# Hybrid decoder trunk in float32, one core: issuing an expert's last down unit and the next expert's first units spread out instead of in one row

**Profile.** One profiled execution on the slowest core, in us unless ns is written; L12 is line 12 of the kernel. 1 busy time (PEld: TensorE's weight loads), 2 busy tenths in 40 slices (PEclk: granted clock), 3 DMA queues, 4 the chain that ended last, 5 costly groups with the idle time before them and its releaser, 6 DMA issues.

```text
span 1300.1 us, 18404 instructions
## 1 busy us (share of the span) xinstructions
PE 1248.1 (96%) x6242; PEld 1041.8 (80%) x6242; DVE 969.6 (75%) x945; ACT 813.6 (63%) x789; POOL 96.0 (7%) x126
## 2 busy tenths in 40 slices
PE   8998999999899989999999999999999999999995
PEld 7997778888689978888787787788787787787884
DVE  5756655544554567989889889889889889889885
ACT  4375343444346545777777677777677677677773
POOL 5100100000110102000000000000000000000000
PEclk9999999999999989999999999999999999999998
DMA  9732255567454326999999999999999999999991
GB/s 323 261 114 97 76 173 190 194 191 248 154 166 130 98 81 241 367 367 340 355 369 368 354 370 368 354 371 368 354 371 368 354 371 368 354 371 368 360 365 73
DMA packets 269034, 362.88 MB, mean 279 GB/s; under 512 B 12100, under 2 KB 231236, under 8 KB 268996
## 3 DMA queue, kind: packets, MB, share of 16 engines
q1 hardware_dynamic: 264820, 347.19, 79.3%
q0 software_dynamic: 4176, 15.21, 3.9%
HBM read 354.49 MB, written 7.86 MB: 279 GB/s over the span
## 4 chain that ended last, share of the span: by engine, by line
PE 52%; SPq 27%; DMA 6%; DVE 5%; issue 4%; ACT 4%; POOL 0%; ACTq 0%; DVEq 0%; POOLq 0%
SPq L382 20%; PE psum L1468 15%; PE psum L1470 15%; PE psum L1469 15%; SPq L388 7%; DMA raw<-in_moe_w_up 5%; ACT w_high L616 2%; DVE w_low L959 2%; PE psum L1707 1%; PE psum L1495 1%; PE psum L1598 1%; DMA gain<-in_mix_norm 1%; PE psum L1451 1%; DVE rows L970 0%; PE psum L1787 0%
## 5 line engine op out<-in xcount | busy, mean ns | idle before, releaser
L959 DVE TENSOR_TENSOR w_low<-raw,w_high 128x2048 fp32r<-128x2048 f32 x329 | 754.4, 2294 | 192.1 <-ACT w_high L616 187.5
L616 ACT ACTIVATE w_high<-raw 128x2048 fp32r<-128x2048 f32 x329 | 630.1, 1916 | 170.1 <-PE psum L1470 100.0
L1468 PE MATMUL psum<-w_high,act_high 128*128 128x512 f32 x1008 | 407.1, 404 | 5.9 <-DVE act_low L977 3.3
L1470 PE MATMUL psum<-w_high,act_low 128*128 128x512 f32 x1008 | 396.0, 393 | 0.0
L1469 PE MATMUL psum<-w_low,act_high 128*128 128x512 f32 x1008 | 395.7, 393 | 0.0
L1468 PEld LDWEIGHTS psum<-w_high,act_high 128*128 128x128 f32 x1008 | 190.9, 189 | 51.1 <-issue 5.9
L1470 PEld LDWEIGHTS psum<-w_high,act_low 128*128 128x128 f32 x1008 | 190.8, 189 | 41.5
L1469 PEld LDWEIGHTS psum<-w_low,act_high 128*128 128x128 f32 x1008 | 191.3, 190 | 36.5
L1468 PE MATMUL psum<-w_high,hid_high 128*128 128x512 f32 x440 | 172.2, 391 | 2.5 <-DVE hid_low L1262 2.5
L1470 PE MATMUL psum<-w_high,hid_low 128*128 128x512 f32 x440 | 171.7, 390 | 0.0
L1469 PE MATMUL psum<-w_low,hid_high 128*128 128x512 f32 x440 | 171.3, 389 | 0.0
(11 more groups left out here) (224 smaller groups left out, 868.8 us busy)
## 6 DMA issues: line engine op xcount, KB each, us to landing
raw<-in_moe_w_gate SPq DMA_DIRECT2D x176, 512.0 KB, 9.4
raw<-in_moe_w_up SPq DMA_DIRECT2D x176, 512.0 KB, 9.6
raw<-in_moe_w_down SPq DMA_DIRECT2D x88, 1024.0 KB, 10.2
raw<-in_w_in SPq DMA_DIRECT2D x24, 1024.0 KB, 8.9
raw<-in_dense_w_gate SPq DMA_DIRECT2D x22, 512.0 KB, 4.0
raw<-in_dense_w_up SPq DMA_DIRECT2D x22, 512.0 KB, 5.0
raw<-in_dense_w_down SPq DMA_DIRECT2D x11, 1024.0 KB, 4.9
raw<-in_w_out SPq DMA_DIRECT2D x8, 1024.0 KB, 5.3
```

Source lines behind the costliest of these rows:

```text
L616: act.activation(w_high[:, split, :], raw[:, slot, :], ACT.Copy).then_inc(high_done, 1)
L959: dve.tensor_tensor(w_low[:, split, :], raw[:, slot, :], w_high[:, split, :].bitcast(F32), ALU.subtract).then_inc(low_done, 1)
L1468: pe.matmul(dst, lhs_high, rhs_high, start=first, stop=False)
L1470: return pe.matmul(dst, lhs_low, rhs_high, start=False, stop=last)
```

**Old kernel.**

- time, median of 3 (lowest to highest): 1300.48 us (1298.68 to 1300.73)
- the profiled execution: time, span: 1301.83 us, 1300.1 us
- granted TensorE clock: 0.987 of full speed
- TensorE, VectorE, ScalarE busy: 96%, 75%, 63% of the span
- HBM read: 354.49 MB

**Task.**

```python
def _swiglu(u, w_gate, w_up, w_down):
    hid = jax.nn.silu(jnp.einsum('bsd,df->bsf', u, w_gate)) * jnp.einsum('bsd,df->bsf', u, w_up)
    return jnp.einsum('bsf,fd->bsd', hid, w_down)

def _moe(u, router_w, w_gate, w_up, w_down):
    logits = jnp.einsum('bsd,de->bse', u, router_w).astype(jnp.float32)
    top_val, top_idx = lax.top_k(logits, TOP_K)
    gates = jax.nn.softmax(top_val, axis=-1)
    combine = jnp.sum(jax.nn.one_hot(top_idx, N_EXPERTS, dtype=jnp.float32) * gates[..., None], axis=-2)
    y = combine[..., 0:1] * _swiglu(u, w_gate[0], w_up[0], w_down[0]).astype(jnp.float32)
    for e in range(1, N_EXPERTS):
        y = y + combine[..., e:e + 1] * _swiglu(u, w_gate[e], w_up[e], w_down[e]).astype(jnp.float32)
    return y.astype(u.dtype)
```

**Patch.** The down unit of the last step and the two first units of the next expert are no longer issued in one row behind the first pair of steps. The down unit goes behind the second pair, the next expert's first unit behind the third pair and its second unit behind the fourth. Each keeps its own wait. The pairs of an expert are now written out by the program instead of run by a hardware loop on SyncE. The condition in `two_steps` is narrowed so that the written-out pairs keep the waits of the loop.

```diff
@@ -398,7 +398,7 @@
                     step = 2 * it + (1 + c)
                     number = base + it * 6 + (2 + 3 * c)
                     gate_up_unit(w_gate, w_up, ring[0], step, 0, number - back)
-                    if isinstance(it, int) and c == 0:
+                    if isinstance(it, int) and it == 0 and c == 0:
 
                         gate_up_unit(w_gate, w_up, ring[1], step, 4, number + 2 - back)
                         down_unit(w_down, ring[2], step - 1)
@@ -425,14 +425,13 @@
             def expert(e, base, last):
                 gate, up, down = moe_w_gate[0, e], moe_w_up[0, e], moe_w_down[0, e]
                 two_steps(gate, up, down, 0, base, 7)
-
-
+                two_steps(gate, up, down, 1, base, 5)
                 down_unit(down, LAST, STEPS - 1, base + 2)
-                if not last:
-                    first_units(moe_w_gate[0, 1:][e], moe_w_up[0, 1:][e], base + FFN_UNITS,
-                                lambda k: base + (k + 1))
-                with sp.Fori(1, PAIRS) as it:
+                for it in range(2, PAIRS):
                     two_steps(gate, up, down, it, base, 5)
+                    if it < 4 and not last:
+                        gate_up_unit(moe_w_gate[0, 1:][e], moe_w_up[0, 1:][e], FIRST[it - 2], 0, 4 * (it - 2),
+                                     base + (it - 1))
```

**Predicted.** The prediction took transfers to bound the expert loop, at 98 us per expert. No gain kept from the removed wait and perhaps 2 us lost to a dry queue gave 1302 us, range 1293 to 1309.

**Effect.** New time over old: 1.0278, so slower.

The changed kernel takes 1336.62 us (median; 1335.31 to 1337.19) against 1300.61 us for the kernel before, run beside it: 36 us more, a ratio of 1.0278 with a 95% interval of 1.026 to 1.0296. The profiled execution has a span of 1335.0 us and a mean granted TensorE clock of 0.978.

A forecast was written before the change was run, and what follows sets the result against it.

The forecast's parts named there:

- The limit: In the expert loop, transfers set the period: 94 us for an expert's units plus about 4 more, 98 us.
- the argument against the change: At an expert's opening, the queue waits for the third unit split, about 2.9 us later; dry 0 to 1 us per expert.
- The stall that should go: ScalarE's 3.05 us landing wait at 915.5, 1.24 us of idle TensorE, should go: at most 9 us, returning later in the expert.
- The rival for faster: Trough at 912 is bandwidth lost to the burst; spreading returns 1.2 us per expert, giving 1292 us; chance of faster 0.24.
- The floor of TensorE: In the expert loop, TensorE idles only about 1.9 of 93.5 us, so it could do an expert in about 96 us.

**Why the prediction was wrong.**

The main cause: the changed kernel is 36 us (2.8%) slower because the transfers bind the experts and now nearly stop for 4 us once per expert. Behind the first pair of steps SyncE waits for slots to come free. Before, the expert's last down unit stood next in its row, and after it the next expert's two first units: three units with slots of their own, 3 MB of work, the first issued after a wait of 4.9 us and the others within 3.4 us. Now a ring unit stands next (one of those that take the slots 3 to 8 in turn); its slot comes free 2.5 us later, and nothing is issued from 910.4 to 919.3 us. No byte moves from 918.0 to 920.2, and the rate is back above 300 GB/s only at 921.4. The first 26 us of an expert carry 291 GB/s, not 351, so 1.56 MB or 4.2 us of transfer are missing, 1.5 MB of it in 6 us (148 GB/s, not 399), and an expert takes 102.5 us, not 97.95. Two sets of runs bear it out. With the three units kept in one row but one pair later, so that the same place is empty, the opening carried 294 GB/s and the kernel took 1329.0 us. With none, one, two and all three of the units behind the first pair it took 1336.6, 1313.6, 1303.4 and 1300.6 us.

- **The limit was named rightly.** The forecast took the transfers as what sets the period, at 98 us per expert. Bytes per expert are the same in both kernels (97.95 us x 364 GB/s and 102.5 us x 348 GB/s are both 35.7 MB), and with half of every down unit left out the two orders take 1287.0 and 1280.8 us: without that limit the empty stretch (213 GB/s over 14 us) costs nothing.
- **The step that failed: how long the transfers stand still.** It was the argument against the change, that the queue goes dry for 0 to 1 us per expert, 0 to 7 us in all: the next unit is issued 2.9 us later than before, about when the down unit issued just before the wait lands, 8 us after its issue. It measured 4.2 us of missing transfer per expert. The two times were near: the issue came 2.5 us later (the changed kernel's scatter-add is 18.71 us later; 919.34 less these is 900.63, against 898.14), and the landing took 8.5 us, so the issue followed the landing by 0.8 us. What failed is that this difference was taken for the time in which nothing moves. The bytes of the landed unit were nearly all through at 917.4, about 1 us before its landing, and those of the next one flowed at full rate only 2 us after its issue: 4 us with next to nothing, not 0.8. Both ends were left out of the sum. That the 8 us fitted was luck: it was the median of two down units, and in the kernel before the one in question took 10.2 us. Seven experts at 4.2 to 4.6 us make 29 to 32 of the 36 us; the seventh scatter-add comes 32.3 us later than before (1231.64 and 1199.32), and another 2.6 us are added behind it.
- **The stall that should go did go, and came back later, larger.** ScalarE's wait of 3.05 us at the opening is not there any more. In its place it waits 3.05 and 5.31 us further on in the expert, each time for the ring unit behind an inserted unit, and TensorE stands for 3.7 us in one piece. After that piece some eight matmuls start every 0.43 us instead of every 0.23, at the lower clock, which costs about 1.6 us more. The forecast had the stall come back late at the same size, because it held the time of the transfers as fixed; it is longer by what the opening lacks.
- **The rival for faster fell.** It held that the row of three units causes the trough of 309 GB/s behind the scatter-add of the kernel before. Without the row a stretch of 259 GB/s still stands 6 to 10 us behind the scatter-add:

```profile
930.00:934.00 4.00, 4.00 (x19) 3.28 (x18) 3.37 (x3) 2.90 (x2) 0.00 (x0) 1.00 1.03 259
```

- **The floor of TensorE was put too high**, at about 96 us per expert. With half of every down unit left out it did one in 94.66 us. That does not change the sign here.
- **The written-out pairs do nothing:** with them alone the kernel took 1300.55 us.

What stays open: with the last down unit alone put back behind the first pair, 13 us are still lost while the opening is nearly as full as before (339 GB/s, 0.8 us of transfer missing, and an expert 2.8 us longer). So the empty opening is not the only thing that the spread units cost. That kernel shows a late stall, a lower clock behind it and then a SyncE that waits for slots. Which of these drives the others was not separated.

The Trainium skill, "DMA: Bandwidth & Descriptors", section "Anatomy of one DMA — SWDGE (gpsimd) path", says that DMA engines do not wait on semaphores; the wait is on the issuing sequencer, before dispatch. The trace agrees: during SyncE's wait of 8.7 us nothing behind it in the program was issued, and the DMA share was 0.48 over 6 us. The last down unit stood behind it, though its slot must have been free some 2.5 us before the wait ended, as the kernel before issued it then.

**What to carry to other kernels.**

Where one in-order queue feeds slots that come free at the pace of the engines, transfers with slots of their own are filler: put them where the ring has to wait, not where it flows. Here such a place shows in the issues, short ones (0.37 us) with waits for slots between them, while elsewhere many issues take 1 to 3 us. To estimate how long transfers stand still, count from the last byte to the first, not from the landing to the next issue: here that made 4 us of 0.8. And an order is right for one limit only: the same change that costs 36 us while transfers bind gained 6 us when they did not.

**What the runs showed of the hardware.**

Around a pause of the queue, the profile of the changed kernel gives two lags. The moved bytes fell from 430 to 82 GB/s by 917.4 us and to nothing by 918.0, and the 1 MB down unit counted as landed at 918.5. The next unit was issued at 919.34 and the moved bytes passed 300 GB/s at 921.4, 2 us later. It landed in 4.0 us (its gate half), where the halves of gate and up units issued from 936 to 991 us, with transfers queued ahead of them, took 8.9 to 12.1 us.

After a stall of TensorE the granted clock fell for a few microseconds. Timeline of TensorE in the kernel with the last down unit alone put back, the number in brackets being the idle time before:

```profile
973.86 0.39 PE L1469 MATMUL psum<-w_high,hid_low 128*128 128x512 f32 x1
...
977.71 0.69 PE L1706 MATMUL psum<-ident,hidden 128*128 128x128 f32 x2 [2.78 <-DVE hidden L1256]
...
979.27 0.63 PE L1469 MATMUL psum<-w_high,act_low 128*128 128x512 f32 x1
979.69 0.63 PE L1467 MATMUL psum<-w_high,act_high 128*128 128x512 f32 x1
```

Busy time by stretch of the same kernel:

```profile
976.00:984.00 8.00, 6.29 (x16) 4.79 (x17) 6.57 (x5) 4.32 (x4) 0.00 (x0) 0.57 1.08 362
```

Matmuls start every 0.43 us instead of every 0.23, the 1.2 GHz level instead of 2.4 GHz, until about 984 us; the 12 to 13 slow starts cost some 2.5 us, about as much as the stall itself. The 1.24 us of idle per expert in the kernel before left the clock at 1.00. The Trainium skill, "TensorE: Matmul & The Clock Gate", section "HAM oscillation — how this bites in real kernels", describes such a drop behind a wait for transfers. The trace agrees in that: the stall of 2.78 us came behind a wait of ScalarE for a landing (4.11 us), and the drop followed it.
